# Weight preparation moved from one block ahead of the sample's KV cache into pieces between its groups, and a prefetch four steps later

## The chip, the cores and the metric

The kernel runs on all 8 cores of one Trainium2 chip. Each core computes one prompt sequence and one sample sequence of a batch of 8; there is no traffic between cores. The time is that of the slowest core, in device microseconds, from the start to the end of one execution. Each core has five engines that run their own queues in program order: TensorE (PE), ScalarE (ACT), VectorE (DVE), GpSimd (POOL) and SyncE (SP). In this kernel SP issues every DMA.

## What is computed

One layer of a streaming encoder, for a prompt of 4096 tokens and for a sample of 64 tokens with 2048 cached frames, both with model width 1024 and the same weights:

```
h = rmsnorm(x, g1) * (1 + sc1) + sh1          # sc, sh, g: from the condition vector
u, v, c_q, c_kv, k_r = split(h @ w_in)
y_a = gelu(u) * (masked w_s @ gelu(v) + b_s)  # gMLP, chunks of 128
q = rope/norm(rmsnorm(c_q) @ w_uq)            # 8 heads x 96
k, vv = from rmsnorm(c_kv) @ w_ukv and rope(k_r); for the sample also from the cached ckv, krope
y_b = softmax(q k^T, block-causal) @ vv
x = x + g1 * (concat(y_a, y_b) @ w_out)
h2 = rmsnorm(x, g2) * (1 + sc2) + sh2
x = x + g2 * ((silu(h2 @ w_gate) * (h2 @ w_up)) @ w_ffn_out)
```

The weights come in f32. The kernel turns them into bf16 in the layout that it reads later, and folds the gates g1 and g2 into w_out and w_ffn_out, once for the prompt and once for the sample.

## The kernel before

**Order.** A small scheduler (`add`, `dma`) notes for every operation which byte ranges of which buffers it reads and writes, and puts a wait ahead of it for each earlier operation on another engine that it depends on. It reorders nothing: each engine's queue holds its operations in the order of the Python text, and an operation that waits holds up all that stands behind it on its engine. This holds for SP too (L306): a store that waits for an ACT copy holds up every later load. A DMA besides waits for the eighth DMA before it. A DRAM scratch is tracked by the range between its first and its last byte, so that two strided stores into one scratch can count as overlapping, and the later one waits for the earlier one to land.

**Stages.** (1) Constants, and the modulation vectors from w_ada; the gates g1, g2 of both sequences lie in XB. (2) Weight preparation: 40 pieces, each a load of f32 (`ld`), a conversion and the stores to a DRAM scratch (`rest`): 8 of w_in (ACT copy, L438, 4 stores), 3 of w_uq (DVE, L466), 2 of w_ukv (ACT), 8 of w_out (two DVE multiplications by the gates, L492; the last four pieces make 4 stores of 64 partitions, and the odd of them wait for the even), 11 of w_ffn_out with two row blocks each (two DVE multiplications, L512), 8 of w_ffn_in (two ACT copies, 1 store of all 22 column blocks). f32 is staged in KT, bf16 in RK, with two buffers each; the load of piece i+1 stands ahead of the conversion of piece i. Then `S.barrier()`: every engine waits for all that was issued. (3) `process_block(True, 0)`, the sample: x_s into XB, then w_kv and w_ukv into slot 0 of RING (4 slots of 4352 bf16 per partition), then K and V of the 2048 cached frames in 4 groups of 4 key tiles (`kv_steps`): loads of cckv and ckr, a cast on POOL (L662), two transposes on PE (L672), an eviction on DVE (L681), the projection on PE (L693), squares and V on ACT (L705, L707), the norm on DVE and ACT (L713 to L732), K^T by transposes (L750) and evictions on ACT and DVE. Then the norm of x_s, the ring loads of the input weights (w_u, w_v, w_q, w_kv), and the rest of the layer. (4) `process_block(False, blk)` for 8 blocks of 512 prompt tokens.

**The end of a prompt block.** The FFN has two passes of 22 steps. Pass 0 makes gate and up products for all 512 tokens and the output product for tokens 0 to 255; its weights come through RING. Then the next block's norm is done early (`norm_T(..., early=True)`), its transposes reading RI. Pass 1 makes the output product for tokens 256 to 511: per step one load of 256 KB of w_ffn_out into one of four buffers in RI (the region that the early transposes read) and four matmuls (L1339). At step 0 of pass 1, ahead of that step's load, `do_prefetch()` issues the next block's w_u, w_v, w_q, w_kv and w_ukv into the four slots of RING, five DMAs of 3.8 MB. The sample's FFN and the last block's make no such prefetch in a pass 1: seven blocks do.

Of the kernel before, what the change touches and what calls it, by code (L numbers as in the profile page):

```python
# [202 lines left out]
def build_program():  # L203
# [238 lines left out]
    for kc in range(8):  # L442
        fo, bo = prep_bufs()

        def ld(kc=kc, fo=fo):
            dma(KTf(0, 128, fo, (1, 1696)), w_in.d(kc * 128 * 1696, (1696, 128), (1, 1696)))

        def rest(kc=kc, fo=fo, bo=bo):
            act_copy(RK(0, 128, bo, (1, 1696)), KTf(0, 128, fo, (1, 1696)))
            dma(s_win_u.d(kc * 128, (4096, 128), (1024, 4), (1, 128)), RK(0, 128, bo, (128, 4), (1, 128)))  # L450
            dma(s_win_v.d(kc * 512, (4096, 128), (1, 512)), RK(0, 128, bo + 512, (1, 512)))
            dma(s_win_q.d(kc * 384, (3072, 128), (1, 384)), RK(0, 128, bo + 1024, (1, 384)))
            dma(s_win_kv.d(kc * 288, (2304, 128), (1, 288)), RK(0, 128, bo + 1408, (1, 288)))
        pieces.append((ld, rest))
    for kc in range(3):
        fo, bo = prep_bufs()

        def ld(kc=kc, fo=fo):
            dma(KTf(0, 128, fo, (1, 768)), w_uq.d(kc * 128 * 768, (768, 128), (1, 768)))

        def rest(kc=kc, fo=fo, bo=bo):
            sc = CF(0, 128, C_QNG + kc, (1, 1))
            for (io, n, oo) in ((0, 64, 0), (64, 32, 512)):
                i_ = KTf(0, 128, fo + io, (96, 8), (1, n))
                o_ = RK(0, 128, bo + oo, (n, 8), (1, n))
                add("dve", lambda e, i_=i_, o_=o_, sc=sc: e.tensor_scalar(out=o_.ap, in0=i_.ap, scalar1=sc.ap, scalar2=None, op0=ALU.mult),  # L466
                    r=[i_, sc], w=[o_])
            dma(s_wuq.d(kc * 768, (2304, 128), (1, 768)), RK(0, 128, bo, (1, 768)))
# [12 lines left out]
    for kc in range(8):
        fo, bo = prep_bufs()

        def ld(kc=kc, fo=fo):
            dma(KTf(0, 128, fo, (1, 1024)), w_out.d(kc * 128 * 1024, (1024, 128), (1, 1024)))

        def rest(kc=kc, fo=fo, bo=bo):
            stg = KTf(0, 128, fo, (1, 1024))
            for v in range(2):
                ob = RK(0, 128, bo + v * 1024, (1, 1024))  # L490
                gb = GBC(v, 0, 0, 1024)
                add("dve", lambda e, stg=stg, ob=ob, gb=gb: e.tensor_tensor(out=ob.ap, in0=stg.ap, in1=gb.ap, op=ALU.mult),  # L492
                    r=[stg, gb], w=[ob])
                if kc < 4:
                    dma(s_wout_a[v].d(kc * 1024, (4096, 128), (1, 1024)), ob)
                else:
                    m = kc - 4
                    dma(s_wout_b[v].d((2 * m) * 1024, (8192, 64), (1, 1024)), RK(0, 64, bo + v * 1024, (1, 1024)))
                    dma(s_wout_b[v].d((2 * m + 1) * 1024, (8192, 64), (1, 1024)), RK(64, 64, bo + v * 1024, (1, 1024)))
        pieces.append((ld, rest))  # L500
    for j2 in range(NJ // 2):
# [4 lines left out]

        def rest(j2=j2, fo=fo, bo=bo):
            stg = KTf(0, 128, fo, (1024, 2), (1, 1024))
            for v in range(2):
# [4 lines left out]
                dma(s_ffn_out[v].d(j2 * 2 * 128 * 1024, (1024, 128), (128 * 1024, 2), (1, 1024)), ob)
        pieces.append((ld, rest))
    for kc in range(8):
        fo, bo = prep_bufs()
# [4 lines left out]
        def rest(kc=kc, fo=fo, bo=bo):
            for gu in range(2):
                act_copy(RK(0, 128, bo + gu * 128, (256, NJ), (1, 128)), KTf(0, 128, fo + gu * DFF, (128, NJ), (1, 128)))
            dma(s_ffn_in.d(kc * 256, (2048, 128), (128 * 2048, NJ), (1, 256)), RK(0, 128, bo, (256, NJ), (1, 256)))
# [12 lines left out]

# [897 lines left out]
```

How the kernel before makes its waits and increments, by code:

```python
        def run(name, e):  # L151
            known = {}
            for op in self.eng_ops[name]:
                for did in sorted(op.deps):
                    dop = ops[did]
                    raw = op.deps[did]
                    if dop.dma:
                        sem, val = dsems[dop.dsem], dop.dval
                    else:
                        if dop.eng == name and not op.dma:
                            if name == "pe":
                                continue
                        sem, val = esem[dop.eng], dop.seq
                    if known.get(sem.num, 0) >= val:
                        continue
                    e.wait_ge(sem, val)
                    known[sem.num] = val
                if op.dma:
                    sem = dsems[op.dsem]
                    if op.dval > 16 and known.get(sem.num, 0) < op.dval - 16:
                        e.wait_ge(sem, op.dval - 16)
                        known[sem.num] = op.dval - 16
                    ins = op.fn(e)
                    ins.then_inc(sem, 16)
                else:
                    ins = op.fn(e)
                    ins.then_inc(esem[name], 1)
# [17 lines left out]
        @block.sync  # L195
        def _(e):
            run("sp", e)
            for k in range(min(NDSEM, self.ndma)):
                n_uses = (self.ndma - 1 - k) // NDSEM + 1
                e.wait_ge(dsems[k], 16 * n_uses)
```

## Time and profile before

| | |
|---|---|
| time, median of 2 runs | 3746.96 us (3736.74 to 3757.18) |
| the profiled execution | 3743.09 us, span of its slowest core 3741.2 us |
| spans of the 8 cores | 3709.6 to 3741.2 us |
| busy share of the span | PE 72%, ACT 37%, DVE 23%, POOL 6% |
| granted clock of PE, mean of the slowest core | 0.783 of full speed |
| weight preparation | about 145 to 440 us of the span |
| KV of the cache | about 440 to 509 us |

The rows below come from the slowest core. Times are microseconds from the start of its span. In a timeline a row is: start, duration, engine, line, operation, tile written from tiles read, how many instructions are merged in it, and in brackets how long the engine had been idle and what released it. SPq is SP's queue: the duration is that of the issue, not of the transfer.

### The profile page before, as it was taken

What the parts mean: (1) busy time and instruction counts of PE and PEld (TensorE: products, weight loads), DVE (VectorE), ACT (ScalarE), POOL (GpSimd) and SP (SyncE); (2) the same over time, 40 slices, a digit from 0 to 9 for tenths busy, and PEclk for the clock granted to TensorE, in tenths of its full rate; (3) what the DMA queues carried; (4) which work ended last, traced back from release to release, by engine and by line L of the source; (5) the groups of instructions that cost most, each with busy time, mean ns of one, the idle gap of its engine ahead of it and who ended that gap; (6) DMA issues with size and microseconds to landing.
All of it is one profiled execution on the core that took longest, in us unless ns stands there. A gap on an engine that the chain in (4) does not pass through costs nothing.

```text
span 3741.2 us, 41994 instructions; the slowest of 8 cores (3709.6 to 3741.2 us)
## 1 busy us (share of the span) xinstructions
PE 2707.8 (72%) x11495; PEld 1093.5 (29%) x11495; DVE 878.2 (23%) x1318; ACT 1374.4 (37%) x2671; POOL 208.0 (6%) x767
## 2 busy tenths in 40 slices
PE   6500165689679767976897688968896788868897
PEld 1100043324233332333233322432242322432233
DVE  0042131332141124113311322213211321112211
ACT  0102343423252225224622373327532583327720
POOL 0000010200010011001000100011000100011000
PEclk9655566759766888788878786978788896988979
DMA  6679727215412621352125211531055101531035
GB/s 207 187 236 311 219 86 249 88 45 176 148 53 91 192 84 60 109 189 75 45 95 192 72 46 49 184 137 49 15 173 173 58 1 59 192 118 57 1 99 163
DMA packets 185306, 447.44 MB, mean 120 GB/s; under 512 B 36469, under 2 KB 69301, under 8 KB 177398
## 3 DMA queue, kind: packets, MB, share of 16 engines
q1 hardware_dynamic: 185082, 444.76, 36.9%
q8 instruction: 104, 1.70, 0.2%
q14 instruction: 120, 0.98, 0.1%
HBM read 390.88 MB, written 53.81 MB: 119 GB/s over the span
## 4 chain that ended last, share of the span: by engine, by line
PE 58%; DMA 16%; DVE 10%; ACT 6%; issue 5%; POOL 2%; SPq 2%; ACTq 0%; DVEq 0%; POOLq 0%
PE ps L1320 9%; PE ps L1323 8%; PE ps L1339 7%; PE ps L1227 6%; PE ps L1275 6%; PE ps L1198 6%; DMA RI<-s_ffn_out 5%; DVE RI L1240 5%; PE ps L1271 3%; PE ps L380 2%; PE ps L1243 2%; PE ps L860 2%; DMA XB<-x_p 2%; DMA s_ffn_in<-RK 2%; SPq L306 2%
## 5 line engine op out<-in xcount | busy, mean ns | idle before, releaser
L1208 ACT ACTIVATE RI<-ps 128x512 bf16<-128x512 f32 (+3 forms) x1176 | 575.2, 571 | 186.4 <-PE ps L1198 180.8
L1227 PE MATMUL ps<-RI,VS 128*65 128x512 bf16 (+4 forms) x1288 | 477.4, 389 | 49.7 <-ACT RI L1208 41.6
L1198 PE MATMUL ps<-RK,KT 96*128 96x512 bf16 (+4 forms) x1288 | 479.0, 394 | 0.5 <-ACT RK L1083 0.5
L1320 PE MATMUL ps<-HT,RING 128*128 128x512 bf16 (+1 forms) x1584 | 356.8, 371 | 46.7 <-ACT HT L587 29.2
L1323 PE MATMUL ps<-HT,RING 128*128 128x512 bf16 (+1 forms) x1584 | 346.7, 363 | 0.0
L1240 DVE RECIPROCAL RI<-RI 1x512 f32<-1x512 f32 (+1 forms) x72 | 218.2, 3032 | 520.8 <-ACT RI L1237 503.4
L1339 PE MATMUL ps<-RI,RK 128*128 128x512 bf16 x704 | 183.4, 408 | 168.2 <-DMA RI<-s_ffn_out 167.2
L1329 ACT ACTIVATE RI<-ps 128x512 f32<-128x512 f32 (+1 forms) x198 | 109.7, 556 | 502.4 <-PE ps L1323 501.9
L1331 DVE TENSOR_TENSOR RK<-ps,RI 128x512 bf16<-128x512 f32 (+1 forms) x198 | 126.5, 639 | 664.9 <-ACT RI L1329 660.4
L1227 PEld LDWEIGHTS ps<-RI,VS 128*65 128x65 bf16 (+1 forms) x1288 | 147.3, 124 | 410.7 <-issue 398.3
L1275 PE MATMUL ps<-RING,RK 64*128 64x512 bf16 (+1 forms) x528 | 237.2, 628 | 0.0
L672 PE MATMUL ps<-CB,RI 128*128 128x128 bf16 (+1 forms) x42 | 7.8, 284 | 304.9 <-DMA RK<-ckr 304.9
L1320 PEld LDWEIGHTS ps<-HT,RING 128*128 128x128 bf16 x1584 | 148.5, 101 | 233.3 <-issue 74.6
L1339 PE MATMUL ps<-RING,RK 128*128 128x512 bf16 (+1 forms) x748 | 199.2, 387 | 10.8 <-DVE RK L1331 10.8
L1323 PEld LDWEIGHTS ps<-HT,RING 128*128 128x128 bf16 x1584 | 148.2, 101 | 170.0 <-issue 6.9
L558 ACT ACTIVATE RK<-XB 128x1024 bf16<-128x1024 f32 (+1 forms) x34 | 35.9, 1057 | 371.5 <-DVE XB L1281 371.5
L1198 PEld LDWEIGHTS ps<-RK,KT 96*128 96x128 bf16 (+1 forms) x1288 | 131.9, 110 | 105.6 <-issue 89.8
L1243 PE MATMUL ps<-RI,CF 1*64 1x512 f32 (+1 forms) x144 | 86.6, 688 | 88.3 <-DVE RI L1240 81.0
L1339 PEld LDWEIGHTS ps<-RI,RK 128*128 128x128 bf16 x704 | 66.1, 103 | 283.3 <-issue 234.6
L438 ACT ACTIVATE RK<-KT 128x2816 bf16<-128x2816 f32 (+2 forms) x28 | 55.9, 2007 | 232.4 <-DMA KT<-w_ffn_in 193.6
L1271 PE MATMUL ps<-RING,RK 128*128 128x512 bf16 (+1 forms) x264 | 124.5, 627 | 10.8 <-DVE RK L1246 10.8
L957 ACT ACTIVATE RI<-ps 128x384 f32<-128x384 f32 (+1 forms) x17 | 8.3, 491 | 327.0 <-PE ps L946 327.0
(203 smaller groups left out, 2651.9 us busy)
## 6 DMA issues: line engine op xcount, KB each, us to landing
RING<-s_ffn_in SPq DMA_DIRECT2D x198, 512.0 KB, 4.8
RING<-s_ffn_out SPq DMA_DIRECT2D x198, 256.0 KB, 4.0
RI<-s_ffn_out SPq DMA_DIRECT2D x176, 256.0 KB, 3.3
XB<-x_p SPq DMA_DIRECT2D x16, 2048.0 KB, 8.1
KT<-w_ada SPq DMA_DIRECT2D x16, 1536.0 KB, 8.7
KT<-w_ffn_in SPq DMA_DIRECT2D x8, 2816.0 KB, 22.2
RI<-x_p SPq DMA_DIRECT2D x32, 512.0 KB, 3.8
y_p<-XB SPq DMA_DIRECT2D x32, 512.0 KB, 3.1
```

Of the source, the lines that this page charges most:

```text
L1198: ins = e.matmul(PS[k](0, rk_, s_ * NQ + c0_, (1, NQ - c0_)).ap, lhsT=KT(0, 96, h * SEQ + kt * 128, (1, rk_)).ap, rhs=QTv(0, 96, h * TB + ...
L1208: add("act", lambda e, pt=pt, k=k, rk=rk, c0=c0, ncol=ncol: e.activation(out=pt.ap, in_=PS[k](0, rk, c0, (1, ncol)).ap, func=AF.Exp, scale ...
L1227: ins = e.matmul(PS[acc](0, 65, c0_, (1, NQ - c0_)).ap, lhsT=VS(0, rk_, kt * 520 + h * 65, (1, 65)).ap, rhs=RIb(0, rk_, pb + s_ * NQ + c0_ ...
L1240: add("dve", lambda e, rc=rc, ob=ob: e.reciprocal(out=rc.ap, in_=RI(64, 1, ob, (1, NQ)).ap), r=[osb], w=[rc])
L1243: add("pe", lambda e: e.matmul(PS[6](0, 64, 0, (1, NQ)).ap, lhsT=CF(64, 1, C_ONE, (1, 64)).ap, rhs=rc.ap, start=True, stop=True), r=[rc, C ...
L1271: ins = e.matmul(PS[k](0, rows, 0, (1, 512)).ap, lhsT=RK(0, 128, O_YA + g * TB + tt * rows, (1, rows)).ap, rhs=RING(0, 128, woa + g * 1024 ...
L1275: ins = e.matmul(PS[k](0, rows, 0, (1, 512)).ap, lhsT=RK(0, 64, O_YB + h * TB + tt * rows, (1, rows)).ap, rhs=RING(0, 64, wb + (h % 4) * 1 ...
L1320: e.matmul(PS[kg](0, 128, 0, (1, NQ)).ap, lhsT=RING(0, 128, wf + kc * 256, (1, 128)).ap, rhs=HT(0, 128, kc * TB, (1, NQ)).ap, start=(kc == ...
L1323: ins = e.matmul(PS[ku](0, 128, 0, (1, NQ)).ap, lhsT=RING(0, 128, wf + kc * 256 + 128, (1, 128)).ap, rhs=HT(0, 128, kc * TB, (1, NQ)).ap, ...
L1329: add("act", lambda e, sg=sg, kg=kg: e.activation(out=sg.ap, in_=PS[kg](0, 128, 0, (1, NQ)).ap, func=AF.Silu), r=[PS[kg](0, 128, 0, (1, NQ ...
L1331: add("dve", lambda e, at=at, sg=sg, ku=ku: e.tensor_tensor(out=at.ap, in0=PS[ku](0, 128, 0, (1, NQ)).ap, in1=sg.ap, op=ALU.mult), r=[PS[k ...
L1339: ins = e.matmul(PS[kk](0, rows, 0, (1, 512)).ap, lhsT=RK(0, 128, j * TB + tt * rows, (1, rows)).ap, rhs=WT(0, 128, wo + half * 512, (1, 5 ...
```

## The change

Four things change. (a) The staging of the pieces moves: f32 goes into RING behind slot 0 (`RINGf`), bf16 into the part of VS behind key tile 16, again two buffers each, 2816 elements wide; the 11 pieces of w_ffn_out become 22 of one row block, the 8 of w_ffn_in become 16 of half the columns, with two loads and one store each: 59 pieces in all. w_ukv is moved ahead of w_uq. (b) The pieces run through `pump(n)`: 10 (w_in, w_ukv) ahead of the sample's block, 11 after each of the four groups of key tiles, and the rest (5) after the last. The barrier goes. (c) XB holds the gates until the last piece of w_ffn_out, so that the load of x_s moves from the start of the sample's block to behind the last piece; the ones in VS behind tile 16 are set again on POOL when the last piece is done. (d) In pass 1 the prefetch stands at step 4 instead of step 0.

```diff
+    RINGf = view(RING, F32)
+    PF = [2176, 4992]
+    PB = [8840, 11656]
     def prep_bufs():
...
-        return (i % 2) * 5632, (i % 2) * 5632
+        return PF[i % 2], PB[i % 2]
...
-    for j2 in range(NJ // 2):
-            dma(KTf(0, 128, fo, (1024, 2), (1, 1024)), w_fo.d(j2 * 2 * 128 * 1024, (1024, 128), (128 * 1024, 2), (1, 1024)))
...
+    for j in range(NJ):
+            dma(RINGf(0, 128, fo, (1, 1024)), w_fo.d(j * 128 * 1024, (1024, 128), (1, 1024)))
...
+            for v in range(2):
+                ob = VS(0, 128, bo + v * 1024, (1, 1024))
+                gb = GBC(v, 1, 0, 1024)
...
+                dma(s_ffn_out[v].d(j * 128 * 1024, (1024, 128), (1, 1024)), ob)
     for kc in range(8):
-            dma(KTf(0, 128, fo, (1, 5632)), w_fi.d(kc * 128 * 5632, (5632, 128), (1, 5632)))
...
+        for jh in range(2):
+            def ld(kc=kc, j0=j0, fo=fo):
+                for gu in range(2):
+                    dma(RINGf(0, 128, fo + gu * 1408, (1, 1408)), w_fi.d(kc * 128 * 5632 + gu * DFF + j0 * 128, (5632, 128), (1, 1408)))
+            def rest(kc=kc, j0=j0, fo=fo, bo=bo):
+                for gu in range(2):
+                    act_copy(VS(0, 128, bo + gu * 128, (256, 11), (1, 128)), RINGf(0, 128, fo + gu * 1408, (128, 11), (1, 128)))
+                dma(s_ffn_in.d(j0 * 128 * 2048 + kc * 256, (2048, 128), (128 * 2048, 11), (1, 256)), VS(0, 128, bo, (256, 11), (1, 256)))
-    pieces[0][0]()
-    for i_, (ld_, rest_) in enumerate(pieces):
-        if i_ + 1 < len(pieces):
-            pieces[i_ + 1][0]()
-        rest_()
-
-    S.barrier()
+    def pump(n):
+        while n > 0 and prep_pos[0] < len(pieces):
+            i_ = prep_pos[0]
+            if i_ == 0:
+                pieces[0][0]()
+            if i_ + 1 < len(pieces):
+                pieces[i_ + 1][0]()
+            pieces[i_][1]()
+            prep_pos[0] += 1
+            n -= 1
+            if prep_pos[0] == len(pieces):
+                add("pool", lambda e: e.memset(VS(0, 128, 17 * 520 + 64, (65, 120), (1, 1)).ap, 1.0),
+                    w=[VS(0, 128, 17 * 520 + 64, (65, 120), (1, 1))])
     add("pool", lambda e: e.memset(VS(0, 128, 64, (65, 256), (1, 1)).ap, 1.0), w=[VS(0, 128, 64, (65, 256), (1, 1))])
+    pump(N_FIRST)
...
-        dma(XB(0, rows, 0, (D, NT), (1, D)), xsrc.d(t0 * D, (D, rows), (rows * D, NT), (1, D)))
+        if not is_s:
+            dma(XB(0, rows, 0, (D, NT), (1, D)), xsrc.d(t0 * D, (D, rows), (rows * D, NT), (1, D)))
...
                 run_chains(chains)
+                pump(11)
             rot_n[0] = 4
+            pump(1000)
+            dma(XB(0, rows, 0, (D, NT), (1, D)), xsrc.d(t0 * D, (D, rows), (rows * D, NT), (1, D)))
...
-                    if j == 0 and do_early:
+                    if j == 4 and do_early:
                         do_prefetch()
```

## Rows read from the trace of the kernel before

**Rows 1.** The page: span, and the chain of work that ended last, by engine.

```profile
span 3741.2 us, 41994 instructions; the slowest of 8 cores (3709.6 to 3741.2 us)
PE 58%; DMA 16%; DVE 10%; ACT 6%; issue 5%; POOL 2%; SPq 2%; ACTq 0%; DVEq 0%; POOLq 0%
```

**Rows 2.** Stretches of the span: length, busy us of engines (instructions), PEclk, DMA share, GB/s.

```profile
145.00:183.00 38.00, 0.00 (x0) 0.00 (x0) 0.00 (x0) 12.86 (x9) 0.00 (x0) 0.50 0.79 229
183.00:250.00 67.00, 0.00 (x0) 0.00 (x0) 25.70 (x24) 2.30 (x4) 0.00 (x0) 0.50 0.66 189
250.00:313.00 63.00, 0.00 (x0) 0.00 (x0) 40.45 (x19) 0.00 (x0) 0.00 (x0) 0.50 0.97 319
313.00:440.50 127.50, 0.00 (x0) 0.00 (x0) 4.50 (x2) 40.80 (x16) 0.00 (x0) 0.50 0.99 288
440.50:512.00 71.50, 39.73 (x224) 22.22 (x224) 35.44 (x82) 31.99 (x68) 14.75 (x38) 0.67 0.35 109
```

**Rows 3.** Timeline of the preparation, conversions, last store, and what follows the barrier.

```profile
199.81 2.36 DVE L492 TENSOR_TENSOR RK<-KT,XB 128x1024 bf16<-128x1024 f32 x2 [9.16 <-DMA KT<-w_out]
...
215.16 2.36 DVE L492 TENSOR_TENSOR RK<-KT,XB 128x1024 bf16<-128x1024 f32 x2 [1.39 <-DMA KT<-w_out]
...
255.94 4.49 DVE L512 TENSOR_TENSOR RK<-KT,XB 128x2048 bf16<-128x2048 f32 x2 [5.93 <-DMA KT<-w_ffn_out]
...
316.16 4.50 DVE L512 TENSOR_TENSOR RK<-KT,XB 128x2048 bf16<-128x2048 f32 x2 [4.22 <-DMA KT<-w_ffn_out]
...
328.32 5.19 ACT L438 ACTIVATE RK<-KT 128x2816 bf16<-128x2816 f32 x2 [130.09 <-DMA KT<-w_ffn_in]
...
428.17 5.19 ACT L438 ACTIVATE RK<-KT 128x2816 bf16<-128x2816 f32 x2 [9.49 <-DMA KT<-w_ffn_in]
433.43 0.36 SPq L306 DMA_DIRECT2D s_ffn_in<-RK  x1
440.48 0.51 SPq L306 DMA_DIRECT2D XB<-x_s  x1
440.52 1.23 POOL L535 MEMSET VS<- 128x256 bf16 x1 [437.08 <-DMA s_ffn_in<-RK]
```

**Rows 4.** Timeline of the cache's KV: first loads, then marks of the first two groups.

```profile
441.66 0.42 SPq L306 DMA_DIRECT2D RING<-s_wukv  x1
442.12 0.43 SPq L306 DMA_DIRECT2D RI<-cckv  x1
...
449.37 0.37 PE L672 MATMUL ps<-CB,RI 128*128 128x128 bf16 x2 [304.91 <-DMA RK<-ckr]
...
450.81 1.86 PE L693 MATMUL ps<-RING,RI 128*128 128x512 bf16 x4
...
466.56 1.87 PE L693 MATMUL ps<-RING,RI 128*128 128x512 bf16 x4
...
478.98 0.42 DVE L762 COPY KT<-ps 96x512 bf16<-96x512 bf16 x1 [0.43 <-PE ps L750]
```

**Rows 5.** Timeline, PE: from the last group to the sample's input projections.

```profile
506.90 2.35 PE L750 MATMUL ps<-CB,RK 128*96 128x128 bf16 x24
512.25 0.60 PE L579 MATMUL ps<-CB,RK 64*128 64x64 bf16 x8 [3.00 <-DVE RK L563]
515.34 2.74 PE L946 MATMUL ps<-RING,HT 128*64 128x384 bf16 x8 [2.49 <-ACT HT L587]
517.87 2.13 PE L1097 MATMUL ps<-RING,HT 128*64 128x288 bf16 x8
```

**Rows 6.** The page, DMA issues: KB each, median us from issue to landing.

```profile
RI<-s_ffn_out SPq DMA_DIRECT2D x176, 256.0 KB, 3.3
KT<-w_ffn_in SPq DMA_DIRECT2D x8, 2816.0 KB, 22.2
KT<-w_ffn_out SPq DMA_DIRECT2D x11, 1024.0 KB, 7.5
KT<-w_out SPq DMA_DIRECT2D x8, 512.0 KB, 4.2
RK<-cckv SPq DMA_DIRECT2D x12, 128.0 KB, 2.4
...
s_wukv<-RK SPq DMA_DIRECT2D x2, 256.0 KB, 3.0
```

**Rows 7.** Pass 1 of the first prompt block: SP, then PE.

```profile
932.99 0.35 SPq L306 DMA_DIRECT2D RING<-s_win_u  x1
...
949.32 8.16 PE L1339 MATMUL ps<-RI,RK 128*128 128x512 bf16 x24 [17.75 <-DMA RI<-s_ffn_out]
...
972.63 2.84 PE L1339 MATMUL ps<-RI,RK 128*128 128x512 bf16 x12 [0.90 <-DMA RI<-s_ffn_out]
```

**Rows 8.** The same pass 1 as stretches (columns as rows 2), prefetch, then the 22 steps.

```profile
932.90:949.30 16.40, 0.00 (x0) 0.02 (x1) 0.00 (x0) 2.88 (x5) 0.00 (x0) 0.54 0.95 348
949.30:975.50 26.20, 23.41 (x88) 8.35 (x88) 0.00 (x0) 0.00 (x0) 0.00 (x0) 0.89 0.63 184
```

**Rows 9.** PE's waits over the whole span: us in total, times, longest.

```profile
PE ps L1339 <- DMA RI<-s_ffn_out: 167.2, 65, 20.2
```

More of the change, by code:

```diff
@@ L445, in ld @@
         def ld(kc=kc, fo=fo):
-            dma(KTf(0, 128, fo, (1, 1696)), w_in.d(kc * 128 * 1696, (1696, 128), (1, 1696)))
+            dma(RINGf(0, 128, fo, (1, 1696)), w_in.d(kc * 128 * 1696, (1696, 128), (1, 1696)))
         def rest(kc=kc, fo=fo, bo=bo):
[L449 to L468, printed above, removed]
+            act_copy(VS(0, 128, bo, (1, 1696)), RINGf(0, 128, fo, (1, 1696)))
+            dma(s_win_u.d(kc * 128, (4096, 128), (1024, 4), (1, 128)), VS(0, 128, bo, (128, 4), (1, 128)))
+            dma(s_win_v.d(kc * 512, (4096, 128), (1, 512)), VS(0, 128, bo + 512, (1, 512)))
+            dma(s_win_q.d(kc * 384, (3072, 128), (1, 384)), VS(0, 128, bo + 1024, (1, 384)))
+            dma(s_win_kv.d(kc * 288, (2304, 128), (1, 288)), VS(0, 128, bo + 1408, (1, 288)))
         pieces.append((ld, rest))
@@ L473, in ld, with rest @@
         def ld(kc=kc, fo=fo):
-            dma(KTf(0, 128, fo, (1, 1024)), w_ukv.d(kc * 128 * 1024, (1024, 128), (1, 1024)))
+            dma(RINGf(0, 128, fo, (1, 1024)), w_ukv.d(kc * 128 * 1024, (1024, 128), (1, 1024)))
         def rest(kc=kc, fo=fo, bo=bo):
             for part in range(2):
-                act_copy(RK(0, 128, bo + part * 512, (64, 8), (1, 64)), KTf(0, 128, fo + part * 64, (128, 8), (1, 64)))
-            dma(s_wukv.d(kc * 1024, (2048, 128), (1, 1024)), RK(0, 128, bo, (1, 1024)))
+                act_copy(VS(0, 128, bo + part * 512, (64, 8), (1, 64)), RINGf(0, 128, fo + part * 64, (128, 8), (1, 64)))
+            dma(s_wukv.d(kc * 1024, (2048, 128), (1, 1024)), VS(0, 128, bo, (1, 1024)))
+        pieces.append((ld, rest))
+    N_FIRST = len(pieces)
+    for kc in range(3):
+        fo, bo = prep_bufs()
+        def ld(kc=kc, fo=fo):
+            dma(RINGf(0, 128, fo, (1, 768)), w_uq.d(kc * 128 * 768, (768, 128), (1, 768)))
+        def rest(kc=kc, fo=fo, bo=bo):
+            sc = CF(0, 128, C_QNG + kc, (1, 1))
+            for (io, n, oo) in ((0, 64, 0), (64, 32, 512)):
+                i_ = RINGf(0, 128, fo + io, (96, 8), (1, n))
+                o_ = VS(0, 128, bo + oo, (n, 8), (1, n))
+                add("dve", lambda e, i_=i_, o_=o_, sc=sc: e.tensor_scalar(out=o_.ap, in0=i_.ap, scalar1=sc.ap, scalar2=None, op0=ALU.mult),
+                    r=[i_, sc], w=[o_])
+            dma(s_wuq.d(kc * 768, (2304, 128), (1, 768)), VS(0, 128, bo, (1, 768)))
         pieces.append((ld, rest))
@@ L484, in ld @@
         def ld(kc=kc, fo=fo):
-            dma(KTf(0, 128, fo, (1, 1024)), w_out.d(kc * 128 * 1024, (1024, 128), (1, 1024)))
+            dma(RINGf(0, 128, fo, (1, 1024)), w_out.d(kc * 128 * 1024, (1024, 128), (1, 1024)))
         def rest(kc=kc, fo=fo, bo=bo):
-            stg = KTf(0, 128, fo, (1, 1024))
+            stg = RINGf(0, 128, fo, (1, 1024))
             for v in range(2):
-                ob = RK(0, 128, bo + v * 1024, (1, 1024))
+                ob = VS(0, 128, bo + v * 1024, (1, 1024))
                 gb = GBC(v, 0, 0, 1024)
@@ L497, in rest @@
                     m = kc - 4
-                    dma(s_wout_b[v].d((2 * m) * 1024, (8192, 64), (1, 1024)), RK(0, 64, bo + v * 1024, (1, 1024)))
-                    dma(s_wout_b[v].d((2 * m + 1) * 1024, (8192, 64), (1, 1024)), RK(64, 64, bo + v * 1024, (1, 1024)))
+                    dma(s_wout_b[v].d((2 * m) * 1024, (8192, 64), (1, 1024)), VS(0, 64, bo + v * 1024, (1, 1024)))
+                    dma(s_wout_b[v].d((2 * m + 1) * 1024, (8192, 64), (1, 1024)), VS(64, 64, bo + v * 1024, (1, 1024)))
@@ L500, in build_program, with ld, rest @@
         pieces.append((ld, rest))
-    for j2 in range(NJ // 2):
+    for j in range(NJ):
         fo, bo = prep_bufs()
-        def ld(j2=j2, fo=fo):
-            dma(KTf(0, 128, fo, (1024, 2), (1, 1024)), w_fo.d(j2 * 2 * 128 * 1024, (1024, 128), (128 * 1024, 2), (1, 1024)))
-        def rest(j2=j2, fo=fo, bo=bo):
-            stg = KTf(0, 128, fo, (1024, 2), (1, 1024))
+        def ld(j=j, fo=fo):
+            dma(RINGf(0, 128, fo, (1, 1024)), w_fo.d(j * 128 * 1024, (1024, 128), (1, 1024)))
+        def rest(j=j, fo=fo, bo=bo):
+            stg = RINGf(0, 128, fo, (1, 1024))
@@ L509, in rest @@
             for v in range(2):
-                ob = RK(0, 128, bo + v * 2048, (1024, 2), (1, 1024))
-                gb = R(bass.AP(XB.h, (v * 2 + 1) * 1024, [[XB.F, 128], [0, 2], [1, 1024]]), XB.root, (v * 2 + 1) * 4096, (v * 2 + 2) * 4096)
+                ob = VS(0, 128, bo + v * 1024, (1, 1024))
+                gb = GBC(v, 1, 0, 1024)
                 add("dve", lambda e, stg=stg, ob=ob, gb=gb: e.tensor_tensor(out=ob.ap, in0=stg.ap, in1=gb.ap, op=ALU.mult),
                     r=[stg, gb], w=[ob])
-                dma(s_ffn_out[v].d(j2 * 2 * 128 * 1024, (1024, 128), (128 * 1024, 2), (1, 1024)), ob)
+                dma(s_ffn_out[v].d(j * 128 * 1024, (1024, 128), (1, 1024)), ob)
@@ L515, in build_program @@
         pieces.append((ld, rest))
     for kc in range(8):
-        fo, bo = prep_bufs()
-        def ld(kc=kc, fo=fo):
-            dma(KTf(0, 128, fo, (1, 5632)), w_fi.d(kc * 128 * 5632, (5632, 128), (1, 5632)))
[L522 to L525, printed above, removed]
@@ L526, in build_program @@
-        pieces.append((ld, rest))
-    pieces[0][0]()
-    for i_, (ld_, rest_) in enumerate(pieces):
-        if i_ + 1 < len(pieces):
-            pieces[i_ + 1][0]()
-        rest_()
-    S.barrier()
+        for jh in range(2):
+            fo, bo = prep_bufs()
+            j0 = jh * 11
+            def ld(kc=kc, j0=j0, fo=fo):
[5 more added lines that the diff above has]
+                dma(s_ffn_in.d(j0 * 128 * 2048 + kc * 256, (2048, 128), (128 * 2048, 11), (1, 256)), VS(0, 128, bo, (256, 11), (1, 256)))
+            pieces.append((ld, rest))
@@ new lines, in build_program @@
+    prep_pos = [0]
+    def pump(n):
[11 more added lines that the diff above has]
+                    w=[VS(0, 128, 17 * 520 + 64, (65, 120), (1, 1))])
```

## The prediction

> **What bounds the kernel now.** I read the page first, then the span cut into stretches, then the timelines of the preparation, of the cache's KV and of one block's pass 1, and last the waits of PE. The chain that ended last is PE for 58% and DMA for 16% of 3741 us [rows 1]. The stretches show where the DMA part sits. From 145 to 440 us PE does nothing; w_ffn_out (250 to 313) and w_ffn_in (313 to 440) run with the DMA engines busy for 97% and 99% of the time, at 319 and 288 GB/s; w_out (183 to 250) runs at 66% and 189 GB/s, held up by its own stores. In the KV stretch that follows the DMA engines are busy for 35% only [rows 2]. So a DMA-bound stretch of some 290 us and a compute-bound one of some 60 us stand one behind the other, and laying one under the other could give at most those 60 us. The second place is pass 1: in the first prompt block PE stood for 17.75 us before its first matmul, because the five prefetch DMAs were issued at 933 us, ahead of the load that it waited for [rows 7]; over the span these waits sum to 167 us [rows 9].
>
> **Why little of the KV work can go under the preparation.** Nothing is reordered. After group g of key tiles stand 11 pieces on SP, on DVE (w_uq, w_out, w_ffn_out) or on ACT (w_ffn_in), and behind these stand group g+1's loads of cckv and ckr on SP and its evictions L681 on DVE. So group g+1 can't start before the last store of the 11 pieces has been issued. And the conversions of those pieces stand on DVE and ACT behind the last evictions of group g. Groups and pieces alternate; they don't overlap. What overlaps is one load that was issued ahead and a second one whose buffer is free: two pieces per group find their data landed.
>
> **The sum, part by part**, against the stretch from 145 us to the sample's w_kv projection (L1097 at 517.87 [rows 5]):
>
> 1. w_in, w_uq, w_ukv, w_out: the same sizes, stores and waits, only in another order: nothing. The first copy into VS now waits for the memset of VS, 1.23 us [rows 3]: +1.
> 2. w_ffn_out: before, nine intervals from 255.94 to 316.16 give 6.69 us a piece [rows 3], 11 pieces 73.6. After, 22 half pieces; two in each of two pumps have their data and cost the two DVE operations, 2.36 as in w_out [rows 3]. The other 18 lie between half of 6.69 (3.35, DMA-bound) and what w_out's first four pieces of the same size cost, (215.16 - 199.81) / 4 = 3.84 [rows 3]. I take 3.6, since w_out's wait between its stores is not there: 4 x 2.36 + 18 x 3.6 = 74.2, +0.6 (-4 to +5).
> 3. w_ffn_in: before 112.7 from the last DVE operation's end at 320.66 to 433.36, 14.26 a piece [rows 3]. After: two half pieces cost their copies, 2.6 each (half of 5.19), 14 cost 7.13 at the same DMA rate: 105, -7.7. Per half piece the floor is 2.16 MB at 348 GB/s, the best rate shown [rows 8], 6.2; the top, at the 273 GB/s of w_out's first four pieces (1.05 MB in 3.84 us), 7.9: -21 to +3.
> 4. The barrier goes: from 433.79 to 440.48 [rows 3], -6.7. No other engine waits for the last store now, except what reads it far later.
> 5. The start of KV: before, 440.48 to 449.37 [rows 3, 4], 8.9. After, the load of w_ukv must wait for its last store to land (3.0 [rows 6]), then as before from 441.66 to 449.37 [rows 4]: 10.7, +2.
> 6. The groups: before, 449.37 to 509.25 [rows 4, 5], 60, with the next group's loads hidden. After, the first takes 15.6. The other three start cold: eight issues at 0.45 us, 2.4 for the last landing [rows 4, 6], about 0.5 for cast and transposes, 6.5 together, and then 12.8 from the projection to the last eviction (466.56 to 479.40 [rows 4]): 19.3 each. The fourth has 1.4 MB of w_ffn_in queued ahead of its loads, of which some has drained: +2.5. 15.6 + 3 x 19.3 + 2.5 = 76, +16 (if the cold start hid wholly, -3; if it cost what the first start did, 8.9, +23). The PE clock adds nothing: the projection's first four matmuls took 1.86 us in the first group, right behind an idle PE, and 1.87 in the second [rows 4].
> 7. The tail: before, from 509.25 to 517.87, 8.6 [rows 5], with x_s and the ring loads long landed. After, x_s, w_u, w_v, w_q, w_kv and w_ukv are issued behind the last piece, 4.06 MB in units of 1024 KB. The trace has the same bytes once: the prefetch plus one load of 256 KB, 16.3 us from 933.0 to 949.3 [rows 7]. Ahead lies the last store, 0.7 MB, 2 us at 348 GB/s [rows 8]: 18.3, +9.7 (+6 to +14). Norm and transposes of x_s, 6 us, are covered by it, and so is the memset of VS on POOL, behind which only the rope tables stand; without that cover it would cost the landing of the last store.
>
> Sum: 1 + 0.6 - 7.7 - 6.7 + 2 + 16 + 9.7 = **+15 us**.
>
> 8. Pass 1, in seven blocks. The 22 steps took 949.32 to 975.47, 1.19 us each [rows 7], at 184 GB/s [rows 8]: with four buffers a step is a load's 3.3 us [rows 6], a step's matmuls and two waits, divided by four. The first four loads now come ahead of the prefetch; their four steps run under it. But the load of step 4 stands behind the prefetch, which is four loads later: 1.05 MB at the 348 GB/s of that stretch [rows 8], 3.0 us. The gain is 4 x 1.19 - 3.0 = 1.75 us a block, **-12 us** in seven. The bulk of the 17.75 us stays; it moves from ahead of step 0 to ahead of step 4. Bounds: nothing, if the moved loads cost their full 1.19 each; -33, if they delay step 4 not at all. The prefetch lands 3 us later, still ahead of its use behind the 22 steps.
>
> Together +3 on the profiled execution's 3743.1: **3746 us**. That execution lies 3.9 under the median of the runs, so the sum on the median would be 3750.
>
> A row and a rule: the stretch with 512 KB loads moved 189 GB/s, the one with 1 MB loads 319 [rows 2]; a load took 4.2 us at 512 KB and 7.5 at 1 MB [rows 6]. The Trainium skill, "DMA: Bandwidth & Descriptors", section Bandwidth, says to batch DMAs to 1 MiB or more for 75% of peak, and this change cuts most pieces to under that. The two landings hardly bear it out (two of 4.2 against one of 7.5, 0.9 us), so the sum uses neither; what the rule would make of the time is rival three.
>
> **Rivals.** *One, the groups do hide.* If the pieces' transfers were deep enough to run on under the chains, the three later groups (58 us) would cost nothing beside the DMA-bound pieces: 3746 - 58 = 3688. For it: 35% DMA in KV against 97 to 99% in the pieces [rows 2]. Against: two buffers hold at most 2.9 MB, and every further load needs a conversion that stands behind the group. *Two, pass 1 gains its four steps whole*, -33 instead of -12: 3725. For it: the wait is there in each block. Against: the DMA engines were busy for 95% of it [rows 8], so moved bytes must be paid. *Three, slower: small pieces starve the DMA engines.* If the 57.7 MB of w_ffn_out and w_ffn_in (loads and stores) ran at w_out's 189 GB/s [rows 2], they would take 305 us instead of some 180: 3746 + 125 = 3871. It decides (over 75 us) once the two fall below some 227 GB/s. Against it: w_out's 189 holds the four pieces whose stores wait for each other; its first four moved 1.05 MB in 3.84 us [rows 3], 273 GB/s. The rule named above is the page's version of this rival; by the first four pieces, the trace gives it little. *Four, the alternation costs more than I count*: 8.9 us per cold group, a long tail, w_ffn_in at 7.9 us a half piece, and no gain in pass 1: 3746 + 7 + 4 + 11 + 12 = 3780.
>
> **How the numbers follow.** Chances: the forecast as worked out 0.62; one 0.12; two 0.10; four 0.10; three 0.06. The time is that of the forecast. The range reaches down past rival two, leaving out rival one, and up to rival four: 3712 to 3782. Over 2% is 75 us, about what a measurement of this kernel can tell from no change: rival one alone stays within it, and only one and two together (3667) pass it; rival three passes it upwards. Faster 0.05, same 0.89, slower 0.06.
>
> **What would show it.** After: the stretch without much PE ends about 15 us later, though it now has four islands of KV work; each later group's first projection comes some 6 us after its loads were issued, and DVE's w_out and w_ffn_out operations fill the gaps between islands; the DMA share inside an island is low; the sample's L1097 stands near 533. In pass 1: four steps soon after the early transposes, then a wait of 10 to 14 us at step 4, and the block ends 1 to 2 us sooner. I am wrong if the islands overlap with conversions of later pieces, if w_ffn_out's pieces come more than 4 us apart, or if step 4 finds its load landed.

## The result, and the profile after

The changed kernel takes 3763.4 us against 3745.1 us before (medians of 35 and 33 runs). In some executions of either kernel four or all eight cores show a lower clock and the time is longer; the ratio of the others, which is used from here on, is 1.0035, 95% interval 1.0021 to 1.0048, so the change costs 13 us, 8 to 18. The forecast was 3746, that is +3 on the profiled execution or no change, with 3712 to 3782 around it. The time lies in the range, but the change is slower by more than its noise. The two parts moved the ways that the sum gave them, not by its sizes: it had +15 and -12; the traces give +25 and about -10, and the times of the two parts alone (e1, e2) +16 and -8.

The page of the changed kernel (its slowest core is core 7) hardly differs from [rows 1]:

```profile
span 3756.4 us, 41927 instructions; the slowest of 8 cores (3730.3 to 3756.4 us)
...
PE 59%; DMA 16%; DVE 10%; ACT 6%; issue 5%; POOL 2%; SPq 2%; ACTq 0%; DVEq 0%; POOLq 0%
```

The slowest core is another one in each run, so everything below is read on core 3, the core of the rows of before, and on the mean of the eight. Stretches of the changed kernel on core 3 (columns as in [rows 2]): w_in and w_ukv, most of a pump of w_ffn_out, the third group, most of w_ffn_in, the tail:

```profile
145.40:191.00 45.60, 0.00 (x0) 0.00 (x0) 0.00 (x0) 14.56 (x11) 1.24 (x2) 0.50 0.81 204
...
300.40:338.50 38.10, 0.00 (x0) 0.00 (x0) 21.15 (x18) 0.00 (x0) 0.00 (x0) 0.50 0.77 254
338.50:360.30 21.80, 11.28 (x56) 6.14 (x56) 8.98 (x22) 7.42 (x16) 3.20 (x8) 0.58 0.28 83
424.00:530.00 106.00, 0.00 (x0) 0.00 (x0) 0.00 (x0) 39.55 (x29) 0.00 (x0) 0.50 0.99 295
530.00:544.00 14.00, 3.11 (x16) 1.89 (x17) 0.90 (x2) 3.92 (x11) 0.63 (x1) 0.50 0.96 322
```

PE has no matmul in the piece stretches, and the DMA engines are busy for 28% of the group's: groups and pieces alternate. w_ffn_out, at 97% and 319 GB/s before [rows 2], now runs at 77% and 254 GB/s; w_ffn_in keeps its 99%. The groups' first projections and the sample's w_kv projection (L1118 here, L1097 before [rows 5]), core 3:

```profile
205.54 1.87 PE L710 MATMUL ps<-RING,RI 128*128 128x512 bf16 x4
...
281.95 1.86 PE L710 MATMUL ps<-RING,RI 128*128 128x512 bf16 x4
...
345.71 1.87 PE L710 MATMUL ps<-RING,RI 128*128 128x512 bf16 x4
...
407.00 1.86 PE L710 MATMUL ps<-RING,RI 128*128 128x512 bf16 x4
...
544.02 2.01 PE L1118 MATMUL ps<-RING,HT 128*64 128x288 bf16 x8
```

The preparation starts up to 14 us earlier or later from core to core in both kernels, so the stretch of the preparation and the cache's KV is counted from the first gate matmul (L422: 130.46 before, 131.38 after on core 3) to that projection. It is 387.4 before and 412.6 after on core 3. For all runs, the ratio of the times, and in us, as means of the eight cores of the profiled execution, that stretch and what follows it:

| kernel | ratio to before (95%) | L422 to the w_kv projection | from there to the end |
|---|---|---|---|
| before | 1 | 387 | 3203 |
| changed | 1.0035 (1.0021 to 1.0048) | 412 | 3193 |
| e1, prefetch at step 4 alone | 0.9979 (0.9956 to 1.0001) | 388 | 3200 |
| e2, the rest alone | 1.0044 (1.0012 to 1.0075) | 410 | 3201 |
| e3, changed, loads ahead of the pieces | 0.9962 (0.9938 to 0.9986) | 381 | 3211 |
| e4, changed, three buffers | 1.0004 (0.9975 to 1.0033) | 396 | 3197 |
| e6, changed, not interleaved | 0.9989 (0.9963 to 1.0015) | 399 | 3197 |
| e7, changed, a piece per step | 0.9876 (0.9841 to 0.9910) | 362 | 3213 |
| e8, before, prefetch spread | 0.9960 (0.9934 to 0.9986) | 393 | 3204 |
| e9, e7 with e4 and e8 | 0.9822 (0.9797 to 0.9848) | 347 | 3201 |
| e10, before, no barrier | 1.0015 (0.9979 to 1.0050) | 391 | 3224 |
| e11, before, eight buffers, step 8 | 0.9966 (0.9830 to 1.0103) | 394 | 3167 |
| e12, e7 with e4 and e11 | 0.9748 (0.9722 to 0.9774) | 347 | 3161 |
| e13, before, eight buffers, step 0 | 0.9906 (0.9876 to 0.9935) | 398 | 3177 |

Each row of the last two columns is one execution. The last column scatters by some 10 us with the clock (3193 to 3213 among the kernels with the prefetch at step 4; e10's 3224 came with a mean granted clock of 0.780, against 0.787 before). The stretch differs between two sets of runs: e1 to e4 ran on one chip and e6 to e13 on another, and with the old preparation it is 387 and 388 (before, e1), but 391 to 398 in the second set (e8, e10, e11, e13). So a stretch of e6 to e12 that is set beside the changed kernel's 412 looks some 6 us worse than it is; the ratios don't have this fault, since each set has its own runs of the kernel before.

### The profile page after: what moved, and what is told of

It is laid out like the page before. It is cut to its first block, busy times and chain, and to the rows that moved or that the text cites. A ratio compares the mean times of both kernels' runs of the same rounds, so it can differ in the third digit from the quotient of the medians.

```text
span 3756.4 us, 41927 instructions; the slowest of 8 cores (3730.3 to 3756.4 us)
## 1 busy us (share of the span) xinstructions
PE 2725.5 (73%) x11495; PEld 1099.2 (29%) x11495; DVE 879.5 (23%) x1340; ACT 1377.3 (37%) x2687; POOL 208.5 (6%) x768
## 4 chain that ended last, share of the span: by engine, by line
PE 59%; DMA 16%; DVE 10%; ACT 6%; issue 5%; POOL 2%; SPq 2%; ACTq 0%; DVEq 0%; POOLq 0%
PE ps L1341 9%; PE ps L1344 8%; PE ps L1360 7%; PE ps L1296 6%; PE ps L1248 6%; PE ps L1219 6%; DMA RI<-s_ffn_out 6%; DVE RI L1261 5%; PE ps L1292 3%; PE ps L380 2%; PE ps L881 2%; PE ps L1264 2%; DMA RING<-w_ffn_in 2%; DMA XB<-x_p 2%; SPq L306 1%
## 5 line engine op out<-in xcount | busy, mean ns | idle before, releaser
L1360 PE MATMUL ps<-RI,RK 128*128 128x512 bf16 x704 | 193.3, 428 | 138.7 <-DMA RI<-s_ffn_out 137.7
L596 PE MATMUL ps<-CB,RK 128*128 128x128 bf16 (+1 forms) x272 | 29.2, 301 | 157.3 <-DVE RK L580 157.3
```

The costliest lines, as they stand in the source:

```text
L1360: ins = e.matmul(PS[kk](0, rows, 0, (1, 512)).ap, lhsT=RK(0, 128, j * TB + tt * rows, (1, rows)).ap, rhs=WT(0, 128, wo + half * 512, (1, 5 ...
```

## The experiments

**Which part costs what: e1 and e2.** e1 is the kernel before with the line below, e2 the changed kernel with its reverse.

```diff
-                    if j == 0 and do_early:
+                    if j == 4 and do_early:
                         do_prefetch()
```

> The kernel before with one edit: the prefetch of the next block's input weights stands at step 4 of pass 1 instead of step 0. Theory: the move is worth 1.75 us in each of seven blocks by the sum, and the two traces give 10 us between L1097 and the end, so 10 to 12 us faster than before, 3733 to 3736 against 3745; the first prompt block's pass 1 shows a wait of 8 to 9 us at step 4. Rival (the later part of the changed kernel is shorter only because its blocks start at other times): no change, within 3 us of before.

> The changed kernel with the prefetch put back to step 0: staging, piece sizes, pumps, no barrier and the late load of x_s remain. Theory (the parts add up): 25 us slower than before, 3768 to 3772, all of it ahead of the sample's w_kv projection. Rival (the sum of the prediction was right for this part and the rest lies elsewhere): 15 us slower, 3760.

e1 measures -0.21%, -8 us, below the 10 to 12 expected, and its interval (-16 to 0) just holds no change; that the part is real shows in the trace, where the time from the early transposes to the next block's first projection falls from 44.7 to 43.7 us, as a mean over seven blocks on eight cores. e2 measures +0.44%, +16 us (+4 to +28), with its stretch 23 us longer. -8 and +16 add to the changed kernel's +13 within the intervals. So the loss is the preparation's; of the two figures expected for it (25 and 15) the trace gives the larger, the time the smaller, and the interval of the time holds both.

**What the pieces of w_ffn_out wait for: e4.**

```diff
-        fo, bo = prep_bufs()
+        fo, bo = [3200, 6016, 7040][j % 3], [8840, 10888, 12936][j % 3]
...
+            load_to(i_ + 3 if FO0 <= i_ < FO0 + NJ - 2 else i_ + 2)
```

> The changed kernel with three buffers instead of two for the 22 pieces of w_ffn_out, and loads issued two pieces ahead; sizes as they are. Theory: the 4.1 us that such a piece takes in the changed kernel (the prediction had 3.6) are a load's latency, two conversions and the next load's issue shared by two buffers; with three the pace falls to the DMA-bound 3.3 to 3.5 and the two stretches together get 10 to 14 us shorter. Rival (transfers of 512 KB and 256 KB are too small to fill the DMA engines): the pace stays at 4.0 or more.

The stretch is 16 us shorter than the changed kernel's, and the time 12 us (1.0004 against 1.0035). DVE in the second pump on core 3, first the changed kernel (the two landed pieces, the load of the third on SP, the third piece with the fourth merged, and the eleventh), then e4 (fourth and eleventh piece); behind each the stretch in between, columns as in [rows 2]:

```profile
295.73 4.62 DVE L516 TENSOR_TENSOR VS<-RING,XB 128x1024 bf16<-128x1024 f32 x4
298.63 0.38 SPq L306 DMA_DIRECT2D RING<-w_ffn_out  x1
...
303.44 4.82 DVE L516 TENSOR_TENSOR VS<-RING,XB 128x1024 bf16<-128x1024 f32 x4 [3.10 <-DMA RING<-w_ffn_out]
...
336.14 2.36 DVE L516 TENSOR_TENSOR VS<-RING,XB 128x1024 bf16<-128x1024 f32 x2 [1.72 <-DMA RING<-w_ffn_out]
...
303.44:336.14 32.70, 0.00 (x0) 0.00 (x0) 18.79 (x16) 0.00 (x0) 0.00 (x0) 0.50 0.77 257
```

```profile
306.35 2.36 DVE L518 TENSOR_TENSOR VS<-RING,XB 128x1024 bf16<-128x1024 f32 x2 [0.67 <-DMA RING<-w_ffn_out]
...
328.41 2.36 DVE L518 TENSOR_TENSOR VS<-RING,XB 128x1024 bf16<-128x1024 f32 x2 [0.20 <-DMA RING<-w_ffn_out]
...
306.35:328.41 22.06, 0.00 (x0) 0.00 (x0) 16.52 (x14) 0.00 (x0) 0.00 (x0) 0.50 1.01 326
```

Here eight intervals are 4.09 us each with two buffers, and seven 3.15 with three, at 326 GB/s with the DMA engines busy all the time (1.01). The 4.09 is one pump of one core: over both pumps and all eight cores the two figures are 3.77 (3.54 to 4.11 from pump to pump) and 3.12, a pump of 11 pieces takes 40.2 us with two buffers and 31.9 with three, and from its fourth to its eleventh piece e4 moves 342 GB/s. The transfers are the same 512 KB and 256 KB. The Trainium skill's rule from the prediction ("DMA: Bandwidth & Descriptors", Bandwidth) gives no account of this: it was depth, not size, that the small pieces lacked. e4 has a third buffer for both f32 and bf16, so it doesn't tell which of the two it was.

**What a group waits for: e3 and e6.** e3 issues the next group's cckv and ckr ahead of the pieces (first diff); e6 puts all pieces, and x_s, ahead of the first group (second; the lines on x_s are left out).

```diff
+                run_chains(chains, 1)
+                if gi_ + 1 < 4:
+                    run_chains(groups_[gi_ + 1], 0, 1)
                 pump(11)
```

```diff
-    pump(N_FIRST)
+    pump(1000)
...
-                pump(11)
```

> The changed kernel with the loads of cckv and ckr of group g+1 issued ahead of the 11 pieces that stand between the groups, so that no group starts cold. Theory: a cold start costs 6 us ahead of the first projection, of which some 1 us stays; three of them, 13 to 17 us faster than the changed kernel. Rival (the groups' time is set by the last eviction and the conversions behind it, the loads land in time anyway): within 3 us.

> The changed kernel with all 59 pieces ahead of the first group and x_s loaded at the start of the sample's block: the sizes, buffers and the missing barrier stay, the interleaving goes. Theory (groups and pieces alternate, so interleaving hides two loads per group and pays three cold starts and a tail): 22 pieces of w_ffn_out at 4.1 us cost 16 us more than before, the missing barrier gives 7 back; the stretch up to L1097 is 395 to 402 us long, against 387 before and 412 changed, that is 10 to 17 us faster than the changed kernel. Rival (the interleaving hides some KV work, the losses are all in the small pieces): slower than the changed kernel by up to 15 us.

e3's stretch is 31 us shorter than the changed kernel's, twice the expectation (by time, 0.9962 against 1.0035, 27 us). The end of the first pump on core 3, the changed kernel and then e3:

```profile
263.95 2.36 DVE L496 TENSOR_TENSOR VS<-RING,XB 128x1024 bf16<-128x1024 f32 x2 [5.98 <-DMA RING<-w_out]
267.69 0.56 SPq L306 DMA_DIRECT2D RING<-w_ffn_out  x1
268.40 7.25 SPq L306 DMA_DIRECT2D s_wout_b<-VS  x4
275.75 0.53 SPq L306 DMA_DIRECT2D RI<-cckv  x1
...
281.95 1.86 PE L710 MATMUL ps<-RING,RI 128*128 128x512 bf16 x4
```

```profile
260.78 2.36 DVE L496 TENSOR_TENSOR VS<-RING,XB 128x1024 bf16<-128x1024 f32 x2 [5.71 <-DMA RING<-w_out]
263.06 0.28 DVE L698 COPY RI<-ps 128x256 bf16<-128x256 bf16 x1
...
263.49 1.86 PE L710 MATMUL ps<-RING,RI 128*128 128x512 bf16 x4 [46.42 <-DVE RI L698]
...
265.26 7.25 SPq L306 DMA_DIRECT2D s_wout_b<-VS  x4
```

In the changed kernel the conversions end at 266.3, but the loads of cckv stand on SP behind stores that wait for each other, until 275.75, and the projection starts 15.6 us after the last conversion. In e3 casts and transposes have run during the pump, only L698 waits for DVE, and the projection starts 0.4 us after the last conversion, under the same stores. The expectation had counted the cold start alone, not the stores ahead of it. e6's 399 lies where the theory put it (395 to 402): without any interleaving the same pieces are 13 us faster than with it by the stretch, and 17 by the time (0.9989 against 1.0035).

**Whether the KV work can be hidden at all: e7.** One piece after each step, the next group's loads two steps early.

```diff
+                for si in range(1, 12):
+                    run_chains(chains, si, si + 1)
+                    if si == 9 and gi_ + 1 < 4:
+                        run_chains(groups_[gi_ + 1], 0, 1)
+                    pump(1)
```

> The changed kernel with one piece after each of the 11 steps of a group instead of 11 pieces behind it, and the next group's loads issued ahead of the last two steps. Theory (order on DVE, ACT and SP is what keeps KV work from going under the transfers): the groups' 13 us go under the pieces for the most part; the stretch up to L1118 shrinks from 412 to 350 to 375 us. Rival (the steps' own operations now stand in the loop of load, conversion and store, and with two buffers they lengthen each piece by as much): 400 us or more.

362, 50 us less than the changed kernel, and 1.24% faster than before; by the time it is 60 us faster than the changed kernel (0.9876 against 1.0035). DVE in the second group on core 3: a group's reciprocals and products lie between the conversions of pieces.

```profile
293.29 2.36 DVE L516 TENSOR_TENSOR VS<-RING,XB 128x1024 bf16<-128x1024 f32 x2 [0.26 <-DMA RING<-w_ffn_out]
295.57 0.19 DVE L742 RECIPROCAL RI<-RI 128x8 f32<-128x8 f32 x1
295.68 0.28 DVE L742 RECIPROCAL RK<-RK 128x8 f32<-128x8 f32 x3
297.80 2.36 DVE L516 TENSOR_TENSOR VS<-RING,XB 128x1024 bf16<-128x1024 f32 x2 [1.84 <-DMA RING<-w_ffn_out]
300.08 0.69 DVE L749 TENSOR_TENSOR RI<-ps,RI 128x512 bf16<-128x512 f32 x1
```

**Pass 1: e8, e11 and e13.** e8 spreads the five prefetch DMAs over steps 4, 8, 12 and 16; e11 and e13 use eight buffers, all of RI that pass 1 finds free, with the prefetch at step 8 and step 0.

```diff
+            if j == 4:
+                dma(*ld_full(s_win_q, 3072)(PRE["wq"]))
+            if j == 8:
+                dma(*ld_full(s_win_kv, 2304)(PRE["wkv"]))
...
```

```diff
-                    WT, wo = RIb, 4096 + (j % 4) * 1024
+                    WT, wo = RIb, (j % 8) * 1024
```

> The kernel before with the five prefetch DMAs spread over pass 1: w_q at step 4, w_kv and w_ukv at step 8, w_u at step 12, w_v at step 16. Theory (pass 1 is limited by four buffers' latency behind the prefetch, and the DMA engines are busy for 58 to 63% of the time that follows it): the prefetch runs in the gaps, the whole goes near its DMA-bound 9.8 MB at 348 GB/s, 28 us instead of 45 from the early transposes to the next block's first projection; 8 to 15 us in each of seven blocks, 60 to 100 us faster than before. Rival (each prefetch DMA stalls the four buffered loads behind it, so that the sum of the waits stays): within 15 us of the kernel with the prefetch at step 4.

> The kernel before with eight buffers in RI instead of four for pass 1's loads of w_ffn_out, and the prefetch at step 8. Theory (what the move to step 4 moved but didn't remove is the prefetch's transfer ahead of a latency-bound loop of four buffers): eight steps run under the prefetch and the remaining 14 at PE's own 0.9 us instead of 1.2, so 45 us from the early transposes to the next block's first projection become 33 to 38, 50 to 80 us in seven blocks. Rival (the DMA engines' rate sets pass 1, not the latency): no more than twice the gain of step 4, under 20 us.

> The kernel before with eight buffers in pass 1 and the prefetch still at step 0. Theory: the prefetch's 16 us stay ahead of step 0, the 22 steps behind it run at 0.9 to 1.0 us instead of 1.19: 45 us become 39 to 41, 30 to 40 us in all. Rival (the DMA rate): within 10 us of before.

From the last early transpose to the next block's first projection the timelines give, as a mean over seven blocks on eight cores, 44.7 us before, 43.4 changed, 43.6 in e8, 38.8 in e11 and 40.2 in e13. So e8's theory fell: the waits are cut up, to 16.2 us a block in all against 17.4 in the changed kernel, and the lower clock behind each takes back what that gains (below). PE in e8's first prompt block (core 0), then in e11's (core 3):

```profile
933.26 5.94 PE L1353 MATMUL ps<-RI,RK 128*128 128x512 bf16 x19 [6.62 <-DMA RI<-s_ffn_out]
...
946.88 5.08 PE L1353 MATMUL ps<-RI,RK 128*128 128x512 bf16 x16 [3.76 <-DMA RI<-s_ffn_out]
...
960.47 6.02 PE L1353 MATMUL ps<-RI,RK 128*128 128x512 bf16 x20 [3.58 <-DMA RI<-s_ffn_out]
```

```profile
948.15 8.55 PE L1339 MATMUL ps<-RI,RK 128*128 128x512 bf16 x32 [6.58 <-DMA RI<-s_ffn_out]
967.13 14.48 PE L1339 MATMUL ps<-RI,RK 128*128 128x512 bf16 x56 [10.42 <-DMA RI<-s_ffn_out]
```

With four buffers e8's transfers of 0.75 to 1.1 MB still cost waits, 3.4 and 3.1 us at steps 8 and 16 and 0.5 and 0.7 at steps 4 and 12 (means over blocks and cores), beside the 5.7 ahead of step 0; with eight the 14 steps behind the prefetch run without a wait, at 1.03 us. Depth alone gives 4.5 us a block (e13), and with the prefetch at step 8 it is 5.9 (e11). e13's 40.2 is what was expected (39 to 41); e11's 38.8 falls short of the 33 to 38, since a wait of 7 to 10 us for the prefetch (core 3) stays. By time e13 is 0.94% faster, 35 us, as expected; e11's interval is too wide to say, its trace has 37 us less behind the preparation than before.

**The barrier alone: e10.** The kernel before with one line less.

```diff
-    S.barrier()
```

> The kernel before without the barrier behind the weight preparation. Theory (the barrier holds x_s, w_kv and the cache's loads for the landing of the last store, 6.7 us in the rows of before): 5 to 7 us of the stretch up to L1096 go. Rival (K^T is written to KT and the staging lies in KT and RK, so the groups wait for the same last conversions and stores anyway): 0 to 2 us.

Time and stretch don't settle it: 1.0015 with 0.9979 to 1.0050 around it, and a stretch of 391 where the five kernels with the barrier scatter from 387 to 398. The trace does, where the barrier stood. e10, core 5: the last conversion, the last two stores and x_s on SP, and the first projection.

```profile
436.40 13.96 SPq L306 DMA_DIRECT2D s_ffn_in<-RK  x2
443.93 5.19 ACT L438 ACTIVATE RK<-KT 128x2816 bf16<-128x2816 f32 x2 [8.03 <-DMA KT<-w_ffn_in]
450.41 3.28 SPq L306 DMA_DIRECT2D XB<-x_s  x1
...
464.24 1.86 PE L692 MATMUL ps<-RING,RI 128*128 128x512 bf16 x4
```

x_s is issued right behind the last store, where it waited for 6.2 to 6.5 us in the kernels with the barrier. But from the last conversion's end to the first projection it is still 15.7 us as a mean of the eight cores, against 16.4 to 17.0 in the five kernels with the barrier: 0.7 to 1.3 us gained, not 5 to 7. The issues and loads behind the store take longer in its place (from the first load of cckv to the projection 9.6 us, against 7.9 to 8.5). That is what the rival expected, though not for its reason.

**All together: e9 and e12.** The changed kernel with e7's and e4's edits, and for pass 1 those of e8 (e9) or e11 (e12).

> The changed kernel with one piece per step, the next group's loads ahead, three buffers for w_ffn_out, and the prefetch spread over pass 1. Theory (the parts add up): 16 us from the third buffer, 40 from the steps, 60 to 100 from the spread prefetch: 3600 to 3650 us. Rival (the parts take the same DMA time): no better than the spread prefetch on the kernel before.

> The changed kernel with one piece per step, the next group's loads ahead, three buffers for w_ffn_out's pieces, eight buffers in pass 1 and the prefetch at step 8. Theory (the parts add up): 65 us from the preparation and 50 to 80 from pass 1, both against the changed kernel, 3610 to 3650 us. Rival (pass 1 doesn't gain): 3690, as with the spread prefetch.

e9's preparation gains what was expected and its spread prefetch nothing. e12 is 2.5% faster than before and 2.9% faster than the changed kernel (0.9748 / 1.0035), some 3650 us on the 3745 of before, at the end of the range expected. Of these 94 us the traces show 82: 40 from the preparation, 42 behind it; the set's old preparation (391 to 398) makes the first some 4 to 11 us more.

## Why the prediction was wrong, point by point

- **The order on the queues** (groups and pieces alternate): right. e6 shows that the interleaving as written costs 13 to 17 us, e7 that it is the order of the text that stops it and not the engines. Rival one, hidden groups, is most of what e7 gets, not what this change gets.
- **Term 2, w_ffn_out, mis-sized: the step that failed ahead of pass 1.** A pump of 11 pieces was 37.1 us in the sum, two landed pieces and nine at 3.6; it took 40.2 as a mean of both pumps on eight cores. So the nine cost 3.95 each, above the bounds of 3.35 to 3.84. (The sign named in the prediction, more than 4 us, was met by core 3's second pump, 4.09, and not by the mean.) Two things were left out. The third piece's load is not in flight when the pump starts, since both buffers are full: it is issued behind the stores of the first, at 298.63 (the rows above e4's), and its conversion starts at 303.44, so that it costs 5.5 us as a mean. The others come at 3.77, about the 3.8 of w_out's first four before (mean of eight cores): the 0.24 us that the sum took off from 3.84, for a wait between stores, were not gained. The loads didn't get slower: from issue to landing they take 4.6 us (median over eight cores), as w_out's did before (4.6; 4.2 on core 3 [rows 6]). With a third buffer the pump takes 31.9 (e4).
- **The two pumps in the whole.** The two intervals between first projections that hold them (61.2 and 63.1, means of eight cores) are 4.8 and 4.2 us longer than the sum's terms for them: 6 us for the pumps, 2 for the groups (14.0 and 13.4 us from projection to last eviction, 12.8 in the sum), 1 for the starts. That is 9 of the 10 us by which the stretch missed.
- **Term 3, w_ffn_in:** 105 expected, 107.5 on core 3 from the fourth group's last eviction (419.8) to the last conversion's end (527.3): right, DMA-bound at 99%.
- **Terms 4 and 5, the barrier and the start of KV:** the sum is right, a part of it is not. Together they were -4.7; from the last conversion ahead of the first group to the first projection it is 10.7 us in the changed kernel against 16.6 before (means of eight cores), -5.9. But the barrier's -6.7 was wrong as a price: by e10's trace it is worth about 1 us by itself. That the start is shorter in the changed kernel since a store of 256 KB instead of 1.4 MB stands ahead of it is likely, and no run tests it.
- **Term 6, the cold starts:** 6.2, 6.7 and 7.9 us from the first load's issue to the first projection on core 3, against 6.5, 6.5 and 9: right as the change stands. But the price of the order was more than the cold starts: e3 gets 31 us by issuing those loads earlier, since stores of w_out stood in front too. The sum had those stores in w_out's own time.
- **Term 7, the tail:** 16.2 from the issue of x_s to the w_kv projection against 18.3: close.
- **Term 8, pass 1, mis-sized: the other step that failed.** The mechanism was right in kind: the four steps run under the prefetch, then step 4 waits. But the four steps came 6.3 us after the transposes, and the wait at step 4 was 8.3 (means over seven blocks on eight cores), where 10 to 14 were expected. On core 3 PE's waits for these loads fell from 167.2 us [rows 9] to:

```profile
PE ps L1360 <- DMA RI<-s_ffn_out: 122.1, 56, 8.9
```

  Over the eight cores the waits in the seven blocks fell by 3.1 us a block, but a block got only 1.3 us shorter, not 1.75. The clock took the rest back: the one long wait became two, and PE restarts at the lower of its two levels (1.2 GHz, 0.50 of full speed) after both. Before, from the first step's start, then the changed kernel, from step 0, through the wait, and from step 4 (core 3, columns as in [rows 2], the share after the busy times is the granted clock, as a mean of the stretch):

```profile
949.30:957.50 8.20, 8.16 (x24) 2.85 (x24) 0.00 (x0) 0.00 (x0) 0.00 (x0) 0.66 0.51 124
957.50:975.50 18.00, 15.24 (x64) 5.50 (x64) 0.00 (x0) 0.00 (x0) 0.00 (x0) 1.00 0.68 211
```

```profile
961.70:967.30 5.60, 5.50 (x16) 1.93 (x16) 0.00 (x0) 0.00 (x0) 0.00 (x0) 0.65 1.03 410
967.30:975.50 8.20, 0.00 (x0) 0.02 (x1) 0.00 (x0) 0.00 (x0) 0.00 (x0) 0.81 0.99 330
975.50:981.90 6.40, 6.32 (x20) 2.27 (x20) 0.00 (x0) 0.00 (x0) 0.00 (x0) 0.71 0.52 141
981.90:997.10 15.20, 12.28 (x52) 4.58 (x52) 0.00 (x0) 0.00 (x0) 0.00 (x0) 1.00 0.66 206
```

  The traces of all cores show the size. At the lower level the matmuls start 0.42 us apart, at the upper 0.22; before, 12.8 starts a block were at the lower, after 22.5 of some 87 (mean over seven blocks on eight cores). That is some 9.6 times 0.21, 2.0 us a block, and the time outside the waits grew by 1.9. In e8, with more waits, it is 28.1 starts, and what its waits lose against before (4.3 us) comes back but for 1.1. The sum took 4 x 1.19 us from an average over slow and full steps and left the second restart out. This is counted from the traces; no run changes the clock by itself.

With 40.2 for 37.1 us a pump (+6), groups and starts as measured (+3), and 1.3 for 1.75 us a block (+3), the sum goes from +3 to +15; measured +13, 8 to 18. The preparation's part of this rests on the traces: the time of e2, +16 with 4 to 28 around it, would also fit the sum's own +15.

## What to carry to other kernels

In this kernel, code that was put between other code in program order overlapped with it only on the engines and queues that the two don't share: piece by piece between the steps, with the next loads issued first, it was 50 us faster than in lumps, and the lumps were slower than no interleaving. When transfers are made smaller, count buffers in flight: latency through two buffers set the pace here, and a third brought more than the old size had. A wait that is taken out of a queue is worth only what the work behind it can use: the barrier held SP for 6.5 us and cost about one. A transfer moved behind a few short steps is not hidden by them unless the loads behind it have buffers to wait in.
